# Final norm of the experts' layer joined with the first norm of the layer behind it

**Profile.** One profiled execution on the slowest core, in us unless ns is written; L12 is line 12 of the kernel. 1 busy time (PEld: TensorE's weight loads), 2 busy tenths in 40 slices (PEclk: granted clock), 3 DMA queues, 4 the chain that ended last, 5 costly groups with the idle time before them and its releaser, 6 DMA issues.

```text
span 2660.4 us, 36559 instructions
## 1 busy us (share of the span) xinstructions
PE 2399.6 (90%) x15194; PEld 1591.1 (60%) x15194; DVE 760.0 (29%) x1846; ACT 561.9 (21%) x1418; POOL 48.8 (2%) x69
## 2 busy tenths in 40 slices
PE   6999997899997988979887768989999999999998
PEld 4685875587442433423333225767888788678887
DVE  1010355642121211111111104642441325724431
ACT  2110112511221211212111113441111221522110
POOL 0000000000000000000000000100000000110000
PEclk9999999998999999999999888999999999999999
DMA  8132243045999999999999995323434343123432
GB/s 324 63 127 88 73 190 140 16 176 217 371 404 421 409 420 404 363 420 420 421 420 421 421 420 222 125 75 116 142 128 132 137 145 139 64 79 127 154 123 88
DMA packets 86936, 608.38 MB, mean 229 GB/s; under 512 B 9552, under 2 KB 11728, under 8 KB 16080
## 3 DMA queue, kind: packets, MB, share of 16 engines
q1 hardware_dynamic: 86224, 602.49, 57.7%
q0 software_dynamic: 400, 2.46, 0.2%
q10 hardware_dynamic: 144, 1.05, 0.1%
HBM read 604.91 MB, written 1.05 MB: 228 GB/s over the span
## 4 chain that ended last, share of the span: by engine, by line
PE 70%; DMA 11%; SPq 10%; DVE 4%; ACT 2%; issue 2%; DVEq 0%; POOL 0%; ACTq 0%
PE bank L542 28%; PE bank L572 10%; SPq L838 10%; PE bank L2366 8%; DMA arena<-in_w_e 7%; PE bank L556 4%; DMA ring<-in_w_e 3%; PE bank L2387 3%; PE bank L2127 2%; PE bank L2551 1%; PE bank L2314 1%; PE bank L2153 1%; DMA ring<-in_w_ada 1%; PE bank L2330 1%; PE bank L2602 1%
## 5 line engine op out<-in xcount | busy, mean ns | idle before, releaser
L542 PE MATMUL bank<-arena,ring 128*128 128x272 f32 (+3 forms) x3200 | 762.1, 400 | 4.6 <-ACT arena L892 2.0
L542 PEld LDWEIGHTS bank<-arena,ring 128*128 128x128 f32 x3200 | 609.5, 191 | 149.1 <-issue 48.6
L2366 PE MATMUL bank<-arena 128*32 128x512 f32 x2184 | 275.1, 619 | 50.4 <-DMA arena<-in_w_e 50.4
L572 PE MATMUL bank<-arena,ring 128*128 128x272 f32 (+2 forms) x1216 | 273.7, 388 | 0.0
L572 PEld LDWEIGHTS bank<-arena,ring 128*128 128x128 f32 x1216 | 232.3, 191 | 40.9 <-issue 1.2
L1640 DVE TENSOR_TENSOR arena<-bank,arena 128x256 f32<-128x256 f32 x56 | 23.8, 424 | 796.5 <-PE bank L2343 771.4
L2366 PE MATMUL bank<-ring,arena 128*32 128x512 f32 x1400 | 181.4, 629 | 41.8 <-DMA ring<-in_w_e 39.8
L2366 PEld LDWEIGHTS bank<-arena 128*32 128x32 f32 x2184 | 59.8, 111 | 201.3 <-DMA arena<-in_w_e 101.6
L1757 DVE SCALAR_TENSOR_TENSOR arena<-arena,par 128x272 f32<-128x272 f32 (+1 forms) x296 | 148.8, 503 | 10.5
L2387 PE MATMUL bank<-arena 128*32 128x256 f32 x1824 | 117.9, 405 | 31.4 <-DMA arena<-in_w_e 27.3
L1068 ACT ACTIVATE arena<-bank 32x256 f32<-32x256 f32 x224 | 83.9, 374 | 254.5 <-PE bank L2387 252.1
(11 more groups left out here) (411 smaller groups left out, 2135.2 us busy)
## 6 DMA issues: line engine op xcount, KB each, us to landing
arena<-in_w_e SPq DMA_DIRECT2D x222, 1024.0 KB, 25.8
ring<-in_w_e SPq DMA_DIRECT2D x162, 1024.0 KB, 25.9
ring<-in_w_up SPq DMA_DIRECT2D x44, 1024.0 KB, 4.8
ring<-in_w_l SPq DMA_DIRECT2D x37, 1024.0 KB, 4.8
ring<-in_w_ada SPq DMA_DIRECT2D x24, 1024.0 KB, 6.2
ring<-in_w_proj SPq DMA_DIRECT2D x24, 1024.0 KB, 4.8
ring<-in_w_down SPq DMA_DIRECT2D x32, 704.0 KB, 4.0
ring<-in_w_merge SPq DMA_DIRECT2D x16, 1024.0 KB, 5.0
```

The source lines that it names most:

```text
L542: mm = pe.matmul(o[:, a:n], ring[:, s, k * 256 + c * P:k * 256 + (c + 1) * P], rhs(k), start=(k == 0), stop=(k == KT - 1))
L572: mm = pe.matmul(o[:, a:n], ring[:, s, k * P:(k + 1) * P], rhs(part * kt + k), start=(part == 0 and k == 0), stop=(part == parts - 1 and k ...
L2366: mm = pe.matmul(bank[q * GROUP:(q + 1) * GROUP, hidden_bank(g), :], xe[:, (g // CHUNK) % 2, k, s:s + GROUP], w[:, q * 512:(q + 1) * 512], ...
```

**Old kernel.**

| what | value |
|---|---|
| median of three runs | 2664.84 us |
| the profiled execution, its own time | 2662.27 us |
| its span in the trace | 2660.4 us |
| PE busy over the span | 2399.6 us, 90% |
| DVE, ACT, POOL busy | 760.0, 561.9, 48.8 us |
| share of PE in the chain that ended last | 70% |
| mean granted TensorE clock | 0.963 |

**Computes.**

```python
        x = x + g2 * moe_ffn(modulate(rmsnorm(x, norm2_g[l]), sh2, sc2), ...)
    return rmsnorm(x, final_norm_g)            # y * g, y = x * rsqrt(mean(x*x) + 1e-6)
...
    h = jnp.concatenate([meta, x], axis=1)     # 16 + 256 tokens
    for i in range(DEPTH_2):
        h = h + rms_norm(mixer(rms_norm(h, pre), *mix), post)
        h = h + rms_norm(conv_ffn(rms_norm(h, f_pre), w_up, c_w, c_b, w_down), f_post)
    return h[:, N_META:]
# the first mixer starts with  proj = u @ w_in,  w_in of 1024 x 3328
```

**Change tried.** The sum of the second norm is made from the unnormed rows x. With r = mean(x*x) + eps the final norm gives x g / sqrt(r), and the mean of its squares plus eps, times r, is mean(x*x (g*g + eps)) + eps*eps. So the input of the first unit is x g g' (g' is the gain of the second norm, `fin_g`), its squares are taken with the weight sqrt(g*g + eps) (`fin_w`), and the bias of the root is eps*eps (`eps2`); the meta tokens are taken as before, now by VectorE. The final norm's own sum is a product of those squares with 1 / (g*g + eps) (`fin_inv`) in the weights' place and comes behind `pre_unit`, into bank 4. VectorE inverts its root and norms the rows behind the attention, ahead of `post_norm`, where the rows are first wanted. Four small VectorE operations and one root prepare the constants, early in the program; the count of squares that GpSimd waits for falls by one norm.

```diff
--- before.py
+++ after.py
@@ -158,10 +158,10 @@
 
 
 CONST, NCONST = layout([
-    ("ident", P), ("ones", P), ("eps", 1), ("before", P), ("perm", P), ("mask", 2 * 512), ("cos", T), ("sin", T),
+    ("ident", P), ("ones", P), ("eps", 1), ("eps2", 1), ("before", P), ("perm", P), ("mask", 2 * 512), ("cos", T), ("sin", T),
     ("slot", GROUP * max(CAPACITY)), ("iota", 2 * NE), ("tie", NE), ("tie_col", 1), ("half", 1), ("expert", 1),
     ("ranks", 2 * NE), ("caps", NE), ("slope", HEADS2 + 2), ("pen", 3 * P + L), ("causal", STRIP), ("gsel", 2 * SG - 1)])
-FIRST = 2 * P + 1
+FIRST = 2 * P + 2
 PEN_OFF = -1.0e30
 
 
@@ -225,6 +225,7 @@
     put("causal", strip)
     put("gsel", np.arange(2 * SG - 1)[None, :] == SG - 1)
     put("eps", np.full((P, 1), EPS))
+    put("eps2", np.full((P, 1), EPS * EPS))
     return out
 
 
@@ -663,6 +664,10 @@
         A2 = sb("A2", [P, KT])
         rsc = sb("rsc", [P, TT])
         rconst = sb("rconst", [P, NE])
+        fin_g = sb("fin_g", [P, KT])
+        fin_w2 = sb("fin_w2", [P, KT])
+        fin_w = sb("fin_w", [P, KT])
+        fin_inv = sb("fin_inv", [P, KT])
         gtok = sb("gtok", [P, 4, 16])
         gt1 = sb("gt1", [P, 4, 16])
         gt2 = sb("gt2", [P, 4, 16])
@@ -1009,7 +1014,7 @@
             def sqrt_table():
                 act.activation(lamc[:, 6:7], cst("eps"), ACT.Sqrt)
 
-            sqrt_table()
+            act.activation(fin_w[:, :], fin_w2[:, :], ACT.Sqrt)
             act.wait_ge(sem("merged"), 1)
             for k in range(KT):
                 tile_taken(act, at, k % 2 == 1)
@@ -1143,13 +1148,24 @@
             with act.Else():
                 act.nop()
 
-            for k in range(KT):
-                act.wait_ge(sem("x2_ready"), k + 1)
-                act.activation(sq2[:, k, :], xT[:, k, :], ACT.Square).then_inc(sem("squares"), 1)
-            norm_root(act, at, rs2, T, D)
-
             at.unit = TAIL0
             at.h = 0
+
+            def first_tiles():
+
+                for k in range(KT):
+                    act.wait_ge(sem("x2_ready"), k + 1)
+                    act.activation(ym[:, k, META:], xT[:, k, :], ACT.Copy, scale=fin_g[:, k:k + 1]).then_inc(sem("ug_ready"), 1)
+                    act.activation(sqb[:, k, META:], xT[:, k, :], ACT.Square, scale=fin_w[:, k:k + 1]).then_inc(sem("squares"), 1)
+                at.h += KT
+                at.norm += 1
+                act.wait_ge(sem("norm_sum"), at.norm)
+                act.activation(rsb[:, 0:META], bank[:, NB_NORM, 0:META], ACT.Sqrt, bias=cst("eps"), scale=1.0 / D)
+                act.activation(rsb[:, META:], bank[:, NB_NORM, META:L], ACT.Sqrt, bias=cst("eps2"), scale=1.0 / D)\
+                   .then_inc(sem("norm_root"), 1)
+                at.norm += 1
+                act.wait_ge(sem("norm_sum"), at.norm)
+                act.activation(rs2, bank[:, 4, 0:T], ACT.Sqrt, bias=cst("eps"), scale=1.0 / D).then_inc(sem("norm_root"), 1)
 
             def pre_tiles(g, a=0):
 
@@ -1194,7 +1210,7 @@
             at.ffn = 0
 
             act.dma_start(wlru[:, :, :, :], dram["w_lru"]).then_inc(sem("lru_loaded"), 16)
-            pre_tiles("l0_pre")
+            first_tiles()
             chain(act.activation(lru1[:, :], prm("lru_lam", 0, 8), ACT.Abs))
             act.activation(lru1[:, :], lru1[:, :], ACT.Exp, scale=-1.0).then_inc(sem("lam_exps"), 1)
 
@@ -1476,6 +1492,10 @@
             modulation(2, 3)
             chain(dve.scalar_tensor_tensor(out=A2[:, :], in0=mod[:, 32:40, 0], scalar=1.0,
                                            in1=prm("norm2_g", 0, 8), op0=ALU.add, op1=ALU.mult))
+            chain(dve.tensor_tensor(fin_g[:, :], prm("final_g", 0, 8), prm("l0_pre", 0, 8), ALU.mult))
+            chain(dve.tensor_tensor(fin_w2[:, :], prm("final_g", 0, 8), prm("final_g", 0, 8), ALU.mult))
+            chain(dve.tensor_scalar(fin_w2[:, :], fin_w2[:, :], EPS, None, ALU.add))
+            chain(dve.reciprocal(fin_inv[:, :], fin_w2[:, :]))
             dve.wait_ge(sem("head_root"), 1)
             chain(dve.reciprocal(rs8[:, 0:4, :], rs8[:, 0:4, :]))
             for k in range(KT):
@@ -1713,15 +1733,15 @@
                 more_barrier(dve, 2)
             with dve.Else():
                 dve.nop()
+            dve.wait_ge(sem("w2_item"), NI)
+            meta = hT[:, :, 0:META]
+            chain(dve.tensor_tensor(ym[:, :, 0:META], meta, prm("l0_pre", 0, 8).unsqueeze(2).to_broadcast([P, KT, META]), ALU.mult))
+            chain(dve.tensor_tensor(sqb[:, :, 0:META], meta, meta, ALU.mult))
             for k in range(KT):
                 dve.wait_ge(sem("scattered"), k // 2 + 1)
                 dve.scalar_tensor_tensor(out=xT[:, k, :], in0=bank[:, k // 2, (k % 2) * T:(k % 2 + 1) * T],
                                          scalar=mod[:, 40 + k, 0:1],
                                          in1=xT[:, k, :], op0=ALU.mult, op1=ALU.add).then_inc(sem("x2_ready"), 1)
-            norm_inverse(dve, at, chain, rs2)
-            for k in range(KT):
-                dve.scalar_tensor_tensor(out=xT[:, k, :], in0=xT[:, k, :], scalar=prm("final_g", k),
-                                         in1=rs2, op0=ALU.mult, op1=ALU.mult).then_inc(sem("h_ready"), 1)
 
             def scaled_tile(dst, last_in_unit, a):
 
@@ -1866,6 +1886,11 @@
                     lru_scan(n + 4)
             for k in range(KT):
                 tile_skip(at, True)
+            norm_inverse(dve, at, chain, rs2)
+            for k in range(KT):
+                dve.scalar_tensor_tensor(out=xT[:, k, :], in0=xT[:, k, :], scalar=prm("final_g", k),
+                                         in1=rs2, op0=ALU.mult, op1=ALU.mult).then_inc(sem("h_ready"), 1)
+            dve.wait_ge(sem("h_ready"), KT)
             post_norm()
             ffn(0)
             at.unit += 2 * KT
@@ -2012,14 +2037,14 @@
                     pool.wait_ge(sem("square_part"), (KT - 2) * step + k)
                 pool.nop().then_inc(sem("square_sum"), 1)
 
-            add_squares(0, 6 * KT)
-            add_squares(1, 8 * KT)
+            add_squares(0, 5 * KT)
+            add_squares(1, 7 * KT)
             phase(pool, 5)
             for n in range(ST):
                 pool.wait_ge(sem("ssm_y_read"), n + 1)
                 pool.tensor_tensor(zs[:, n, LATE:], zs[:, n, LATE:], xb[:, n, LATE:], ALU.mult).then_inc(sem("ssm_gated"), 1)
-            add_squares(2, 10 * KT + ST, LATE)
-            add_squares(3, 12 * KT + ST, LAST)
+            add_squares(2, 9 * KT + ST, LATE)
+            add_squares(3, 11 * KT + ST, LAST)
 
 
         @block.tensor
@@ -2506,7 +2531,6 @@
             with pe.Else():
                 pe.nop()
             at.unit = TAIL0
-            norm_sums(pe, at, lambda k: sq2[:, k, :], T)
 
             def ub_k(k):
                 return ub[:, k, :]
@@ -2576,7 +2600,12 @@
                 pe.matmul(bank[:, b + 1, 0:L], wlru[:, 1, n, :], xc[:, n, :], start=True, stop=True)\
                   .then_inc(sem("lru_gates"), 1)
 
+            pe.wait_ge(sem("x2_ready"), 1)
             pre_unit()
+            for k in range(KT):
+                mm = pe.matmul(bank[:, 4, 0:T], fin_inv[:, k:k + 1].to_broadcast([P, P]), sqb[:, k, META:],
+                               start=(k == 0), stop=(k == KT - 1))
+            mm.then_inc(sem("norm_sum"), 1)
             pe.wait_ge(sem("lru_loaded"), 16)
             project(pe, at, 3, ub_k, L, first=ub_first, behind=lambda c: lru_gates(c - 1) if c >= 1 else None)
             at.ub += KT
```

**Forecast.** It took the chain of small steps TensorE waits for between scatter and second unit as the bound: 10 us less, minus 1.5 for the clock and some tenths for constants, gave 8.5 us less, 2656.3 us, range 2653.0 to 2660.5 us.

**After the run.** Run time stayed within half a per cent, down by 0.22%.

| what | before | after |
|---|---|---|
| median, 14 runs each | 2663.22 us (2657.74 to 2667.56) | 2656.54 us (2654.02 to 2659.78) |
| ratio, 95% interval | | 0.9978 (0.9971 to 0.9985) |
| span of the profiled execution | 2660.4 us | 2656.7 us |
| mean granted TensorE clock | 0.963 | 0.960 |

The change makes the kernel 0.22% faster. By the ratio that is 5.9 us of 2663.2 (4.0 to 7.7); the two medians lie 6.7 us apart.

A forecast was written before the change was run, and what follows sets the result against it.

The forecast's parts named there:

- The round trip: Between scatter and second unit, 24.7 us: the first norm's round trip leaves the chain TensorE waits for, 10 us less.
- from then on TensorE has work in hand: From the scatter's end TensorE runs 64 passes at 0.23 us, 14.7 us, to 1634.4 us against 1644.36 us.
- The clock term: Behind the scatter eight to ten passes may still take 0.47 us, costing about 2 us; 1.5 us taken off.
- The rival that the forecast named: Behind the scatter all 64 passes take 0.47 us, 30 us instead of 24.7; time about 2670 us; slower given 0.03.
- ScalarE ahead by 2 us: During the scatter ScalarE does two operations per updated row, one row every 0.44 us, ending about 2 us ahead.
- The weights in time: The first unit's weights should have landed, with the DMA engines full since about 1614 us.
- the second norm hidden: Before the second unit, root, inverse of 1.85 us and scaled rows hide behind the last 32 passes, 7.3 us.
- the late scaling free: Late row scaling, about 5 us of VectorE, falls behind attention with TensorE's whole output projection ahead: costs nothing.
- The constants: Operations preparing the constants: some tenths of a us to be taken off the gain.

**Why the prediction came out as it did.**

The kernel became 0.22% faster, by a ratio of 0.9978 (0.9971 to 0.9985), or 5.9 us; the medians of 14 runs each are 2663.22 and 2656.54 us. The forecast was 2656.3 us, which was meant as 8.5 us less than 2664.84 us. That the time was hit to 0.2 us is luck: the median before came out 1.6 us lower with more runs, and the gain was 1.8 us (by the medians) to 2.6 us (by the ratio) smaller than forecast, and the two errors nearly cancel. The round trip left the chain as forecast. Two steps behind that did not come as forecast: one cost 2.6 us, the other nothing that was seen.

**The main cause of the gain.** TensorE no longer waits for the round trip of the final norm. From the end of the scatter to the start of the second unit the chain was 24.68 us and is now 19.01 us, 5.67 us less, in four terms. Root, inverse, first scaled row and first tile took 3.50 us and are gone. The 16 passes of the final norm's sum took 5.42 us and take 3.45: 1.97 us. The first unit's first tile and the row sums take 9.25 us instead of 9.75: 0.50 us. The pause behind the scatter grew from 2.34 to 2.64 us: minus 0.30. The second and third terms belong together: TensorE paused twice before, and passes at half the clock stood behind each pause, in the sum and in the first unit; now it pauses once. With the sum put back ahead of the first unit, but with nothing waiting for its root, the sum was slow again (5.38 us) and the first unit fast, and the time from the scatter's start to the second unit stayed within 0.14 us (22.67 us, against 22.53 us for the same kernel with the sum behind the first unit). So it is the round trip that counted, and not the place of the matmuls.

**The step that failed: "from then on TensorE has work in hand".** The forecast counted 64 passes of 0.23 us, 14.7 us, back to back from the scatter's end. There was work, but TensorE stood idle for 2.6 us first. Of the 8.5 us that were forecast for this chain 2.8 are missing: the pause is 2.6 of them, passes at half the clock another 0.4, and the passes themselves took 0.2 us less.

What held TensorE was its own branch over expert rounds that these inputs never enter. With that branch left out of TensorE's code the pause fell to nothing: from the scatter's end to the second unit it took 14.3 us instead of 18.8 in the changed kernel with the load of 1 MB issued behind the rows, and 20.2 us instead of 24.5 in the kernel before. These are readings of one profile each. In the times the branch can't be told from the noise: without it the ratio to the kernel before was 0.9971 against 0.9981 (load behind the rows), 0.9992 with an interval of 0.9979 to 1.0004 (kernel before), and in the changed kernel 0.9986 against 0.9978, the other way.

The pause was in the profile before as well, as 2.3 us put down to ScalarE's squares, and the first square had been done about 4 us before TensorE moved. I took the whole time between the two TensorE rows for the round trip. The queue of instruction loads has one packet where the pause begins (the changed kernel, 1621 to 1622 us, the scatter's end being at 1621.75; columns: queue, kind: packets, MB, share of 16 engines):

```profile
q8 instruction: 1, 0.02, 6.1%
```

All five profiles of kernels with the branch have such a packet within 0.3 us of the scatter's end, and none of the three without it has one there.

The Trainium skill, "Runtime: NRT & Kernel Launch", section "Instruction fetch mechanics", says that a taken branch to code outside the loaded pages has to fetch the target page by DMA before the engine goes on; that agrees with the packet, though no run here separates the jump from the load of code behind it. "Advanced Engine Details and Errata" of the Trainium skill, section "Control Flow Timing", puts a compare-and-branch at about 108 ns; the pause measured is over 20 times that, so by that figure it isn't the compare and the jump alone.

**The clock term was right in size.** The forecast took off 1.5 us for passes at half the clock. In the changed kernel 32 passes took 9.25 us where 7.34 would do at 0.23 us each: 1.9 us against 1.5. The rival that the forecast named, all 64 passes at the lower clock, did not come: from 1629 us on every pass of this chain went at 0.23 us or less.

**ScalarE ahead by 2 us: wrong, and it cost nothing that was seen.** The change also issues a load of 1 MB on ScalarE's queue ahead of the rows. The issue took 4.93 us, and ScalarE began 0.5 us after the scatter's end instead of 2 us before it. Issued behind the rows it took 0.38 us and ScalarE began 0.5 us after the first row's start, as forecast, but the time from the scatter's start to the second unit was 22.53 us against 22.57, for TensorE was still held by its branch. It was a second limit hidden below the first.

**The weights in time, the second norm hidden, the late scaling free: right.** The load for the first unit was issued at 1613.96 us and landed 4.8 us later, 3 us before the scatter ended. Root, inverse and scaled rows of the second norm hid behind the last passes: the inverse ran from 1634.42 to 1636.27 us, and the second unit followed the moved sum without a gap. The late scaling takes 5.0 us of VectorE at the start of a projection of over 56 us on TensorE, and from the second unit to the end the kernel takes 1016.0 us before and 1015.9 after.

**The constants.** The forecast meant to take some tenths off for the early operations on constants, but 10 less 1.5 is 8.5 already, so its sum holds nothing for them. The first expert load was issued at 587.1 us before and 590.2 us after, which looks like 3 us lost early. But the four other profiles with the new early code have it at 586.8 to 590.5 us, and the two others with the old one at 587.5 and 588.1 us, so most of this is the scatter between profiles, and a cost of the four small operations can't be told from it.

**What to carry to other kernels.**

When a round trip leaves a chain, ask what else ends inside the same gap: an engine's own branch or a queue's issue shows as idle time "released" by whatever semaphore came last, and a releaser that was done microseconds earlier is the sign to look for it. Passes that stand behind a pause may pay for it a second time through the clock, so the gain of closing a pause is the pause and the slow passes behind it (4.3 us for a pause of 2.3 us in the kernel before, 4.5 us for one of 2.6 us in the changed kernel). Compare profiles by a stretch around the change, not by their spans, when other stages scatter by more than the gain.

**What the runs showed of the hardware.**

- Where TensorE's code has a branch over a long block that isn't entered, TensorE stood idle for 2.3 to 2.6 us between the matmuls on its two sides in all five kernels, and not at all in the three without it (two of them the changed kernel's and one the earlier one's).
- The issue of one 1 MB load on ScalarE's queue took 4.93, 4.76 and 5.47 us where it came at 1614.7 to 1617.3 us, within a few microseconds of SyncE's issues of six loads of 1 MB, and 0.38 us where it came at 1621 us or later, though the DMA engines were at a share of 1.0 at 1622.9 us too. Full DMA engines alone, which I had named as the reason, therefore don't explain it; that more loads were still outstanding at the earlier point is likely but wasn't tried.
- The drop of the clock didn't depend on which work stood there. 16 passes of 256 columns took 5.4 us right behind the pause of 2.3 to 2.6 us, in three kernels with the sum in that place, and 5.4 us as the scatter where a wait of 1.4 us for weights and one of 1.65 us came shortly ahead of it; with no wait directly ahead, or with the one of 1.65 us and at most one of 0.7 us shortly before it, they took 3.5 to 3.7 us.
